# A fourth slot of split weights, and the first gate/up step by token tile

### What does this kernel compute?

```python
for i in range(DEPTH):                      # layers 0 and 1
    q, k, v = project_qkv(x, w_qkv[i], cos, sin)
    ...
    x = layer_norm(alpha * x + a.reshape(B, S, N_HEADS * HEAD_DIM) @ w_o[i], ln_mix_g[i], ln_mix_b[i])
    if i % 2 == 0:
        f = swiglu(x, w_ffn_gate[j], w_ffn_up[j], w_ffn_down[j])
    else:
        f = moe_swiglu(x, w_router[j], w_exp_gate[j], w_exp_up[j], w_exp_down[j])
    x = layer_norm(alpha * x + f, ln_ffn_g[i], ln_ffn_b[i])
    x = x + (p[i] @ w_ple_proj[i]) * jax.nn.sigmoid(x @ w_ple_gate[i])
...
for l in range(DEPTH):                      # layers 2 and 3
    h = _hybrid_mixer(_rmsnorm(x, pre_mix_norm[l]), ...)
    x = x + _rmsnorm(h, post_mix_norm[l])
    u = _causal_dwconv(_rmsnorm(x, pre_ffn_norm[l]) @ ffn_up[l], ffn_conv[l]) + ffn_conv_bias[l]
    gate, val = jnp.split(u, 2, axis=-1)
    x = x + _rmsnorm((jax.nn.gelu(gate, approximate=True) * val) @ ffn_down[l], post_ffn_norm[l])
```

### What does the change do?

The split weights get a fourth slot outside the experts, and `ahead` looks four units on. To make room, `raw` shrinks from six buffers to four; during the experts `vec` and `X` serve as the fifth and sixth, so the loads into them wait until those two are free. The first gate/up step of layers 0, 2 and 3 becomes `first_high` (high weights by each token tile, the first tile between the two turns) and `first_low`. Many walks move behind other work of their engine. The 19 DMAs that fill the rows of `x_by_expert` and `y_by_expert` move from the start to the end of layer 0's attention.

```diff
-WARM_START, WARM_LN, WARM_RMS = 4, 4, 4
+WARM_START, WARM_LN, WARM_RMS = 4, 4, 2
 RAW = 6
+RAW_OUT = 4
+RAW_OVF = 3
 SPLIT = 3
+DEEP = 4
...
-        raw = sb("raw", [P, RAW, UNIT])
-        w_hi = sb("w_hi", [P, SPLIT, UNIT], F32R)
-        w_lo = sb("w_lo", [P, SPLIT, UNIT], F32R)
+        raw_out = sb("raw", [P, RAW_OUT, UNIT])
+        w_hi = sb("w_hi", [P, DEEP, UNIT], F32R)
+        w_lo = sb("w_lo", [P, DEEP, UNIT], F32R)
...
+        raw = [raw_out[:, s, :] for s in range(RAW_OUT)] + [a[:, :, :].rearrange("p a b -> p (a b)") for a in (vec, X)]
...
+            if base is None:
+                no = split_units.index(i) + DEEP
+                if no < len(split_units) and not i < expert_base <= split_units[no]:
+                    split(E, eng, split_units[no])
+            elif E is M or i + SPLIT < TURN:
+                split(E, eng, i + SPLIT)
...
+                                if j < RAW_OUT:
+                                    sp.wait_ge(*at_once(M.lo, "unit", expert_base - RAW_OUT + j))
+                                if j == RAW_OUT:
+                                    sp.wait_ge(*x_ready.at(1, "mix", 1))
+                                if j == RAW_OUT + 1:
+                                    sp.wait_ge(*xg_put.at("all"))
+                                    sp.wait_ge(*at_once(M.act, "scaled"))
+                                    sp.wait_ge(*at_once(M.groups, "moe", "first", "ga", 1))
...
             load_vec(0)
             load_vec(1)
-            for e in range(NE + 1):
-                gp.dma_start(xg[e * S:e * S + P, :], A["x"][0:P, :]).then_inc(*filled.mark())
-                gp.dma_start(yg[e * S + P:(e + 1) * S, :], A["x"][P:S, :]).then_inc(*filled.mark())
...
                 load((pT, A["pT"][L], ("pT", L)))
                 if L == 0:
+                    for e in range(NE + 1):
...
+            def first_high(L, t):
+
+                for i in range(2):
+                    n = unit_at["gu", L, 0, i]
+                    tile_ready((L, "mix"), t, (i,))
+                    pe.wait_ge(*M.hi.at("unit", key_of(n)))
+                    for half in range(2):
+                        for m in range(2):
...
+                            for kc in range(4 * i, 4 * i + 4):
+                                c0 = (kc % 4) * 512 + half * 256 + m * P
+                                nc.tensor.matmul(both, high[place(n)][:, c0:c0 + P], x_both[:, :, kc, t * P:(t + 1) * P],
+                                                 start=(kc == 0 and t == 0), stop=False, skip_group_check=True)
+
+            def first_low(L):
+
+                for i in range(2):
+                    key = ("gu", L, 0, i)
+                    u = unit(M, pe, key)
+                    for half in range(2):
+                        for m in range(2):
+                            for kc in range(4 * i, 4 * i + 4):
+                                c0 = (kc % 4) * 512 + half * 256 + m * P
+                                mm = nc.tensor.matmul(bank[4 + 2 * half + m][:, S:2 * S], u[1][:, c0:c0 + P], xT[0][:, kc, :],
+                                                      start=False, stop=(kc == KC - 1), skip_group_check=True)
...
                 def gate_up(s):
-                    if s < n - 2:
-                        features(L, s, None if s else (L, "mix"))
+                    if s == 0:
+                        first_high(L, 1)
+                        first_low(L)
+                    elif s < n - 2:
+                        features(L, s)
...
                 turn_tile((L, "mix"), 0, lambda t: x_ready.at(L, "mix", t))
-                keep_warm(WARM_LN + (L == 0), 6)
+                if L == 0:
+                    first_high(L, 0)
+                else:
+                    keep_warm(WARM_LN, 6)
                 turn_tile((L, "mix"), 1, lambda t: x_ready.at(L, "mix", t))
...
                 enter("mix", 0)
-                keep_warm(WARM_RMS, turn_bank((L, "mix"), 1, 0))
+                keep_warm(WARM_RMS, 6)
+                first_high(L, 0)
                 enter("mix", 1)
...
 # ScalarE, layers 2 and 3 (VectorE and layer 0 likewise)
                 for s in range(n):
                     b = 4 + 2 * (s % 2)
-                    walk("gu", L, s, 0)
+                    if s:
+                        walk("gu", L, s, 0)
...
                         ins.then_inc(*M.act.mark("tap", L, s, half))
+                    if s == 0:
+                        walk("gu", L, s, 0)
                     walk("gu", L, s, 1)
...
 # VectorE, layers 0 and 1
-                walk("wo", L, 0)
+                if L == 0:
+                    walk("wo", L, 0)
+                else:
+                    split_lo(M, ve, expert_base)
                 half_stats(0, 0, take_wo)
-                walk("wo", L, 2)
                 half_stats(0, 1, take_wo)
                 tile_normed(L, "mix", 4 * L, 0)
...
```

More of the change, by code:

```diff
@@ L253, in build_program @@
         vec = sb("vec", [P, VSLOTS, DM])
+        raw = [raw_out[:, s, :] for s in range(RAW_OUT)] + [a[:, :, :].rearrange("p a b -> p (a b)") for a in (vec, X)]
+        high = [w_hi[:, s, :] for s in range(DEEP)]
+        low = [w_lo[:, s, :] for s in range(DEEP)]
         small = sb("small", [P, 704])
@@ L416, in turn_bank, with at_once @@
         def turn_bank(stage, t, g):
-            return (4 if stage[1] == "mix" else 0) + 2 * t + g
+            return 2 * g + t if stage[1] == "mix" else 2 * t + g
+        def at_once(event, *key):
+            return event.sem, plan.value.get((event.name, key), 1)
         def turn_before(event, *key):
@@ L471, in build_program @@
         TURN = len(EXPERT)
-        assert TURN % RAW == 0 and TURN % SPLIT == 0
+        assert TURN % RAW == 0 and TURN % SPLIT == 0 and TURN % RAW_OVF == 0
         unit_at, n = {}, 0
@@ L487, in split_no, with place, raw_slot, loads_of @@
             return i - sum(1 for w in whole if w < i)
-        def place(i):
-            return split_no(i) % SPLIT
+        def place(i, E=M):
+            if E is V:
+                return i % SPLIT
+            if i < expert_base:
+                return (split_no(i) - split_no(expert_base)) % DEEP
+            if i < after + SPLIT:
+                return (i - expert_base) % SPLIT
+            return (split_no(i) - split_no(after)) % DEEP
+        def raw_slot(i, E=M):
+            if E is V:
+                return i % RAW_OVF
+            if i < expert_base:
+                return i % RAW_OUT
+            k = (i - expert_base) % RAW if i < after else i - after
+            return (expert_base + k) % RAW_OUT if k < RAW_OUT or i >= after else k
+        def loads_of(i):
+            if i < expert_base:
+                return i // RAW_OUT + 1
+            s = raw_slot(i)
+            first = len(range(s, expert_base, RAW_OUT)) if s < RAW_OUT else 0
+            if i < after:
+                return first + (i - expert_base) // RAW + 1
+            return first + NE * TURN // RAW + (i - after) // RAW_OUT + 1
+        split_units = [i for i in range(n) if i not in whole]
+        def before_in_place(i):
+            if expert_base + SPLIT <= i < after + SPLIT:
+                return i - SPLIT
+            if i < expert_base + SPLIT:
+                no = split_no(i) - DEEP
+            elif split_no(i) == split_no(after) + SPLIT:
+                no = split_no(expert_base) - 1
+            else:
+                return split_units[split_units.index(i) - DEEP]
+            return split_units[no] if no >= 0 else -1
         def key_of(i):
@@ L498, in wait_loaded @@
         def wait_loaded(E, eng, i):
-            slot, n = i % RAW, 16 * (i // RAW + 1)
+            slot, n = raw_slot(i, E), 16 * (i // RAW_OVF + 1 if E is V else loads_of(i))
             if E.ev.turn is not None:
-                n = n + E.ev.turn * (16 * TURN // RAW)
+                n = n + E.ev.turn * (16 * TURN // (RAW_OVF if E is V else RAW))
             eng.wait_ge(E.loaded[slot].sem, n)
-            return raw[:, slot, :]
+            return raw[slot]
         def index(key, base=None):
@@ L512, in unit @@
             pe.wait_ge(*E.lo.at("unit", key_of(i)))
-            return w_hi[:, place(i), :], w_lo[:, place(i), :]
+            return high[place(i, E)], low[place(i, E)]
         def released(E, i, *key):
@@ L527, in split_hi @@
             src = wait_loaded(E, ac, i)
-            back = i - SPLIT - (1 if any(i - SPLIT <= w < i for w in whole) else 0)
+            back = before_in_place(i)
             if E is V and i < SPLIT:
                 ac.wait_ge(E.groups.sem, 1 + E.ev.turn * plan.per.get("ovf_groups", 0))
+            elif E is V:
+                ac.wait_ge(*reader(E, i - SPLIT))
             elif back >= 0:
                 ac.wait_ge(*reader(E, back))
-            nc.scalar.copy(w_hi[:, place(i), :], src).then_inc(*E.hi.mark("unit", i))
+            nc.scalar.copy(high[place(i, E)], src).then_inc(*E.hi.mark("unit", i))
         def split_lo(E, ve, i):
             ve.wait_ge(*E.hi.at("unit", i))
```

(86 more changed lines are left out.)

120 lines of the change are left out of this document (63 added, 57 removed).

### What did one profiled run look like?

One profiled execution on the slowest core, in us unless ns is written; L12 is line 12 of the kernel. 1 busy time (PEld: TensorE's weight loads), 2 busy tenths in 40 slices (PEclk: granted clock), 3 DMA queues, 4 the chain that ended last, 5 costly groups with the idle time before them and its releaser, 6 DMA issues.

```text
span 2216.9 us, 30879 instructions
## 1 busy us (share of the span) xinstructions
PE 2178.4 (98%) x11406; PEld 1813.7 (82%) x11406; DVE 1740.0 (78%) x2003; ACT 1424.1 (64%) x1581; POOL 56.4 (3%) x72
## 2 busy tenths in 40 slices
PE   9999999999999999999999999999999999999998
PEld 6788897678888888888888887779978898987888
DVE  7765567688888898888888889867677886776886
ACT  6544444657777777777777777656565556565654
POOL 2000000020000000000000003000000000000000
PEclk9999999999999999999999999999999999999999
DMA  9755554269999999999999999843135454224551
GB/s 386 265 190 189 190 190 179 102 251 388 365 391 369 388 373 384 372 381 379 371 387 359 396 354 396 335 173 131 67 132 201 173 208 143 89 106 153 189 188 60
DMA packets 83235, 573.26 MB, mean 259 GB/s; under 512 B 9712, under 2 KB 10336, under 8 KB 17936
## 3 DMA queue, kind: packets, MB, share of 16 engines
q1 hardware_dynamic: 77472, 545.29, 64.6%
q0 software_dynamic: 5376, 26.12, 3.2%
q10 hardware_dynamic: 288, 0.52, 0.1%
HBM read 564.03 MB, written 17.83 MB: 262 GB/s over the span
## 4 chain that ended last, share of the span: by engine, by line
PE 86%; DVE 7%; ACT 4%; issue 2%; DMA 1%; SPq 0%; ACTq 0%; DVEq 0%
PE bank L806 63%; PE bank L872 10%; PE bank L874 5%; DVE w_lo L538 2%; ACT w_hi L533 2%; PE bank L1158 1%; PE bank L1283 1%; PE bank L1293 1%; PE bank L1198 1%; DVE R L2040 1%; DVE arena L2051 1%; ACT arena L1500 1%; ACT L533 0%; PE bank L927 0%; PE bank L775 0%
## 5 line engine op out<-in xcount | busy, mean ns | idle before, releaser
L538 DVE TENSOR_TENSOR w_lo<-raw,w_hi 128x2048 fp32r<-128x2048 f32 x505 | 1156.0, 2300 | 262.1 <-ACT w_hi L533 260.1
L533 ACT CAST w_hi<-raw 128x2048 fp32r<-128x2048 f32 x505 | 963.7, 1911 | 348.8 <-PE bank L806 259.3
L806 PE MATMUL bank<-w_hi,xT 128*128 128x512 f32 x2368 | 755.1, 393 | 4.9 <-DVE w_lo L538 2.5
L806 PEld LDWEIGHTS bank<-w_hi,xT 128*128 128x128 f32 x2368 | 445.0, 188 | 112.1 <-DVE w_lo L538 11.2
L806 PE MATMUL bank<-w_lo,xT 128*128 128x512 f32 x1184 | 461.5, 390 | 0.0
L806 PE MATMUL bank<-w_hi,aT_hi 128*128 128x512 f32 x864 | 344.1, 398 | 2.3 <-DVE w_lo L538 2.3
L872 PE MATMUL bank<-xT,w_hi 128*128 128x512 f32 x960 | 339.3, 398 | 0.7 <-DVE xT L1995 0.3
L806 PE MATMUL bank<-w_hi,aT_lo 128*128 128x512 f32 x864 | 337.3, 390 | 0.0
L806 PE MATMUL bank<-w_lo,aT_hi 128*128 128x512 f32 x864 | 336.5, 389 | 0.0
L874 PE MATMUL bank<-xT,w_lo 128*128 128x256 f32 x960 | 268.8, 280 | 0.0
L806 PEld LDWEIGHTS bank<-w_lo,xT 128*128 128x128 f32 x1184 | 222.8, 188 | 44.2 <-issue 0.5
(11 more groups left out here) (342 smaller groups left out, 1727.6 us busy)
## 6 DMA issues: line engine op xcount, KB each, us to landing
raw<-in_wu_eg SPq DMA_DIRECT2D x112, 1024.0 KB, 7.4
raw<-in_wu_eu SPq DMA_DIRECT2D x112, 1024.0 KB, 7.2
raw<-in_wu_ed SPq DMA_DIRECT2D x112, 1024.0 KB, 7.2
raw<-in_wu_up SPq DMA_DIRECT2D x44, 1024.0 KB, 4.8
raw<-in_wu_ffn_gu SPq DMA_DIRECT2D x28, 1024.0 KB, 4.8
raw<-in_wu_in SPq DMA_DIRECT2D x28, 1024.0 KB, 4.8
raw<-in_wu_down SPq DMA_DIRECT2D x22, 1024.0 KB, 4.8
raw<-in_wu_ffn_d SPq DMA_DIRECT2D x14, 1024.0 KB, 4.8
```

What stands on the lines that cost most here:

```text
L533: nc.scalar.copy(w_hi[:, place(i), :], src).then_inc(*E.hi.mark("unit", i))
L538: nc.vector.tensor_tensor(w_lo[:, place(i), :], raw[:, i % RAW, :], w_hi[:, place(i), :].bitcast(F32), ALU.subtract) \
L806: mm = nc.tensor.matmul(o, l[i], r[j], start=(first and n == 0), stop=(last and n == 2), skip_group_check=not lone)
```

### How fast was the old version?

| | |
|---|---|
| median of 3 runs | 2219.79 us (2219.09 to 2220.54) |
| profiled execution | 2218.7 us, span 2216.9 us |
| PE matmul busy | 2178.4 us, 98% of the span |
| PE weight load busy | 1813.7 us, 82% |
| VectorE (DVE), ScalarE (ACT) busy | 1740.0 us (78%), 1424.1 us (64%) |
| the chain that ended last | PE 86%, DVE 7%, ACT 4%, issue 2%, DMA 1% |

### Did it help?

New time over old: 1.0044, so close to no change.

The changed kernel takes 2229.83 us (2227.7 to 2230.89) beside 2220.14 us of the kernel before (2219.09 to 2220.7): a ratio of 1.0044, 95% interval 1.0033 to 1.0054. It is 9.7 us slower. The profiled execution took 2229.97 us, with a span of 2228.2 us, 11.3 us longer than before.

The account below looks back on a forecast made before the run. The prediction took TensorE to pace the kernel, with time to win where it waits on VectorE and ScalarE at mixer handovers. Terms 11 + 4 + 10 - 6 = 19 us gave 2201 us, range 2188 to 2215.

Parts of the forecast that it names:

- The first tile's 32 products: Gate/up step: the first tile's products, about 3.7 us, fill TensorE's wait for tile 1; three layers give about 11 us.
- The splits taken off the chain at the entries: Layer 0 loses a 2.19 us low split before its norm, layers 2 and 3 a 1.92 us high split each; 4 us.
- the shorter tail of the first step: Gate/up step: its shorter tail shows more of the following latency, so the splits leaving there count only 4 us.
- The other splits to leave the chain: Layer 1's rotary work and router copy, layer 0's attention, entries of layers 2 and 3: splits leave the chain, 10 us.
- The 6 us charged to the experts: Expert stage: two fewer raw buffers at its start and full DMA engines regain the lost lead slowly; a 6 us cost.
- The slower case named: Expert stage becomes load-bound, stalling some 4 us at each of eight experts: about 2233 us; slower by over 0.2%: chance 0.09.
- A 256-column product: Gate/up step: takes its turn every 0.12 us against 0.23 us for 512 columns, so cutting by tile adds no column time.

### Why was the prediction wrong?

The prediction was 2201 us, 19 us faster. The kernel became 9.7 us slower, since the change starts 10 MB of fills (the 19 transfers into the experts' rows) just where layer 0's weight stream has lost its lead, and since the entries of layers 2 and 3 got longer, not shorter. With the fills put back at the start the changed kernel took 2223.1 us, with the entries put back 2223.8 us, with both 2216.7 us, 0.13% faster than the kernel before (0.03% to 0.22%).

- **The main miss: the fills had no term in the sum.** The diff shows 19 transfers of 512 KB moving to the end of layer 0's attention; the prediction priced loads only at the experts. From the first turn (TensorE's transposition of the first token tile) to the end of its feed-forward stage, layer 0 takes 243.1 us in the kernel before, whether its fills are early or late (with late fills it took 2219.4 us in all, no change), 241.7 us in the changed kernel with early fills, and 248.0 us with late ones. So it is the meeting of the late fills with the rest of the change. The traces show where they meet. With four raw buffers the unit for step 2 is asked for at 103.72 us, in the middle of the fills, and lands 14.6 us later; with six it had been asked for at 81 us. With a fourth slot the split that stands ahead of the hidden product's own split wants that very unit, where the third slot's wanted one asked for at 72 us. VectorE works in program order, so the hidden product (gate times up, the input of the down products), ready since 112.4 us, is split only at 122.5 us, and TensorE waits 3.1 us for it. The next four units are late as well. Whether the shorter ring or the longer look-ahead does more was not separated.
- **The first tile's 32 products were to move into TensorE's wait, 3.7 us in each of three layers; that came out in layer 0 only, and there in part.** (32 turns of 0.12 us are 3.8 us.) In layer 0 the two first steps end 1.4 us earlier: the second tile's turn came 1.4 us later, as VectorE now runs 1.3 us of the first tile's subtractions ahead of the second tile's norm. In layers 2 and 3 the turns were only 5.5 us apart, turn and fillers included, while the first tile's columns are ready 3.4 us after its turn and its products take another 4.1 us. The second turn slid from 5.5 to 9.3 us after the first, and nothing was hidden. With TensorE's old form alone put back each of these stages still took 196.2 us (before 194.2, changed 196.9), with the old order on VectorE and ScalarE put back too 194.4: 1.8 us of the loss come from the new order, 0.7 us from the form.
- **The splits taken off the chain at the entries were priced at 4 us and gave none.** In layer 0 the split of 2.19 us did leave the chain, but TensorE was busy with the output projection until 91.5 us (after: 91.9 us), and the first turn could not begin earlier. In layers 2 and 3 a split of 1.92 us stood on the chain while TensorE's products ran on. That the shorter tail of the first step shows more of the following latency was right: the moved splits now stand between the sums and the hidden product, and the first down product waits 0.9 us. With the first step's split put back ahead of the sums it was worse still, 2232.0 us.
- **The other splits to leave the chain, priced at 10 us, gave nearly nothing.** Layer 1 up to the output projection gained 0.5 us, routing up to the first gathered rows 0.0. In attention a split of 2.29 us still stands ahead of the rotary work after the change. At the router, the two splits of 3.73 us ended 0.26 us after the router's own products, so taking them away could bring no more than that.
- **The 6 us charged to the experts were 0.9.** In the first 40 us of the first expert TensorE stalled once, for 0.7 us, and at a DMA share of 0.98 the stream caught up.
- **The slower case named** (stalls at every expert, 2233 us) came near the measured time by another road; that is luck.

### What carries over to other kernels?

The chain of waits names the releaser that came last, not what its removal is worth: look on the other engines' rows for what would have released the same step next, and on the waiting engine's rows for an actual gap. Products moved into a wait must have their inputs before that wait ends, and must not stand ahead of what ends it. A buffer taken from the load ring for a deeper split means that each unit is asked for later and wanted sooner (here the lead of the first unit of step 2 was 9.6 us); list every transfer in the diff that moves, and see which ring it then meets.

### What did the runs show of the hardware?

- A full DMA system did no harm by itself. In the kernel before with late fills, at 360 GB/s and a share of 0.91, the gate/up units landed after 19.6 us (median of six) and TensorE ran on without a gap; in the changed kernel, at 355 GB/s and after 17.7 us, it lost 6.4 us.
- A wait of 3 us on TensorE was followed by a lower clock in three of the four traces that have it in layer 0. In the window after the 3.1 us wait of the changed kernel the granted clock was 0.83, a mix of its two levels (2.4 and 1.2 GHz), and the 24 down products took 7.3 us, beside 5.6 us in the kernel before. With TensorE's old form put back in layers 2 and 3 the wait was 3.4 us, the clock stayed at 1.00 and the 24 products took 5.7 us. First the changed kernel, then that one:

```profile
120.00:130.00 10.00, 6.88 (x25) 5.36 (x24) 4.63 (x4) 3.26 (x6) 0.00 (x0) 0.83 0.98 381
```

```profile
120.00:130.00 10.00, 5.91 (x26) 4.43 (x24) 5.66 (x5) 3.09 (x6) 0.00 (x0) 1.00 1.02 394
```

- That lower clock did not set layer 0's time: from the first turn the stage took 248.0 us with it and 248.5 us without, where TensorE waited 2.7 us instead of 1.2 us for the sums behind late splits.
- A 256-column product did take half the turn of a 512-column one: at the entry of layer 2 the first tile's 32 products started 0.12 us apart, while in the kernel before the next product started 0.23 us after a 512-column one.
